# Splitting an expert's down matrix by rows instead of by columns

**Profile.** One profiled execution on the slowest core, in us unless ns is written; L12 is line 12 of the kernel. 1 busy time (PEld: TensorE's weight loads), 2 busy tenths in 40 slices (PEclk: granted clock), 3 DMA queues, 4 the chain that ended last, 5 costly groups with the idle time before them and its releaser, 6 DMA issues.

```text
span 1347.2 us, 20449 instructions
## 1 busy us (share of the span) xinstructions
PE 1132.6 (84%) x8602; PEld 760.2 (56%) x8602; DVE 412.2 (31%) x700; ACT 308.0 (23%) x534; POOL 51.0 (4%) x64
## 2 busy tenths in 40 slices
PE   8999999999999878769778966976796697779676
PEld 7999999999985445226333522633352252335223
DVE  6545666675443333003101300300130030013002
ACT  6445576684430100000000000000100000010000
POOL 1110011501000000000000000000000000000000
PEclk9999999999999888779776877977887798779768
DMA  9954554745668999999999999999999999999995
GB/s 314 283 187 139 174 166 148 243 133 185 254 248 323 423 422 421 419 420 420 424 423 423 423 423 420 420 422 423 423 423 423 422 418 420 422 425 422 423 422 236
DMA packets 120306, 471.64 MB, mean 350 GB/s; under 512 B 8547, under 2 KB 69569, under 8 KB 103361
## 3 DMA queue, kind: packets, MB, share of 16 engines
q1 hardware_dynamic: 120256, 470.94, 87.8%
HBM read 468.83 MB, written 2.10 MB: 350 GB/s over the span
## 4 chain that ended last, share of the span: by engine, by line
PE 48%; DMA 41%; SPq 5%; DVE 2%; ACT 2%; issue 1%; DVEq 0%; ACTq 0%
PE bank L1316 24%; DMA ring<-in_w_up 22%; DMA ring<-in_w_down 14%; PE bank L1531 6%; DMA ring<-in_w_gate 5%; SPq L372 5%; PE bank L1482 5%; PE bank L1495 4%; PE bank L1563 3%; PE bank L1546 3%; PE bank L1268 1%; PE bank L1335 1%; DMA x_acc<-in_x 1%; PE bank L1367 0%; PE bank L1439 0%
## 5 line engine op out<-in xcount | busy, mean ns | idle before, releaser
L1531 PE MATMUL bank<-ring,x_exp 128*32 128x512 f32 x2048 | 298.3, 720 | 151.5 <-DMA ring<-in_w_up 104.8
L1531 PEld LDWEIGHTS bank<-ring,x_exp 128*32 128x32 f32 x2048 | 63.0, 121 | 356.3 <-DMA ring<-in_w_up 152.1
L865 DVE TENSOR_TENSOR w_lo<-ring,w_hi 128x1024 fp32r<-128x1024 f32 x116 | 145.4, 1271 | 141.5 <-ACT w_hi L549 141.4
L1563 PE MATMUL bank<-ring,hidT 128*32 128x256 f32 x2048 | 169.9, 501 | 22.0 <-DVE hidT L1223 21.2
L1316 PE MATMUL bank<-hT_hi,w_hi 128*128 128x256 f32 x576 | 164.7, 286 | 1.8 <-DVE hT_lo L836 1.8
L1316 PE MATMUL bank<-hT_hi,w_lo 128*128 128x256 f32 x576 | 163.0, 283 | 0.0
L1316 PE MATMUL bank<-hT_lo,w_hi 128*128 128x256 f32 x576 | 163.0, 283 | 0.0
L549 ACT ACTIVATE w_hi<-ring 128x1024 fp32r<-128x1024 f32 x116 | 121.8, 1059 | 134.7 <-PE bank L1316 134.7
L1218 DVE COPY up_sb<-bank 128x512 f32<-128x512 f32 x32 | 22.1, 692 | 396.2 <-PE bank L1531 396.2
L1563 PEld LDWEIGHTS bank<-ring,hidT 128*32 128x32 f32 x2048 | 84.5, 143 | 96.2 <-issue 77.2
L1316 PEld LDWEIGHTS bank<-hT_hi,w_hi 128*128 128x128 f32 x576 | 110.5, 192 | 2.2 <-issue 2.0
(11 more groups left out here) (229 smaller groups left out, 1163.2 us busy)
## 6 DMA issues: line engine op xcount, KB each, us to landing
ring<-in_w_gate SPq DMA_DIRECT2D x64, 2048.0 KB, 27.3
ring<-in_w_up SPq DMA_DIRECT2D x64, 2048.0 KB, 25.0
ring<-in_w_down SPq DMA_DIRECT2D x64, 2048.0 KB, 34.6
ring<-in_w_in SPq DMA_DIRECT2D x21, 2048.0 KB, 9.1
ring<-in_w_out SPq DMA_DIRECT2D x8, 2048.0 KB, 8.3
x_acc<-in_x SPq DMA_DIRECT2D x4, 1024.0 KB, 8.6
out<-x_acc SPq DMA_DIRECT2D x8, 256.0 KB, 2.2
lru_w<-in_lru_wa SPq DMA_DIRECT2D x1, 384.0 KB, 3.8
```

The lines of the kernel that those rows point to most:

```text
L865: dve.tensor_tensor(w_lo[:, k].rearrange("p c n -> p (c n)"), src, w_hi[:, k].rearrange("p c n -> p (c n)").bitcast(F32), ALU.subtract).th ...
L1531: ins = pe.matmul(dst[SLOTS * j:SLOTS * (j + 1), :], x_exp[:, c, cols], weights[:, cc * F:(cc + 1) * F], start=(c < 4), stop=(c >= KC - 4))
L1563: ins = pe.matmul(b_down[h][SLOTS * n:SLOTS * (n + 1), 0:DB], hidT[:, f, :], weights[:, f * (D // 2) + n * DB:f * (D // 2) + (n + 1) * DB] ...
```

**Old kernel.**

- time, median of 3 runs: 1350.33 us (1348.47 to 1351.5)
- span of the profiled execution: 1347.2 us
- busy: PE / DVE / ACT / POOL: 84% / 31% / 23% / 4%
- read from HBM, written: 468.83 MB, 2.10 MB
- chain that ended last: PE 48%, DMA 41%
- gate and up products, L1531: 298.3 us busy; 151.5 us idle before them
- down products, L1563: 169.9 us busy; 22.0 us idle before them
- copies of the down product, ACT L763 / DVE L1230: 374 / 424 ns each for 32x256
- w_down, time from issue to landing: 34.6 us (median of 64 pieces of 2 MB)

**Computes.**

```python
def expert_block(args):
    xb, e = args                       # rows of the tokens that chose expert e
    hid = jax.nn.silu(xb @ w_gate[e]) * (xb @ w_up[e])   # w_gate, w_up: 2048 x 512
    return hid @ w_down[e]                               # w_down: 512 x 2048
...
y_pad = y_pad.reshape(rows, d) * gate_pad[:, None].astype(y_pad.dtype)
out = jax.ops.segment_sum(y_pad, tok_pad, num_segments=t + 1)[:t]
```

**Modification.** A piece of w_down is half of its rows: of the four rows that a partition holds, two, which lie in one run of 16 KB. Before, it was half of the columns of all four rows, four runs of 4 KB in each partition. The down product of an expert now gathers in one bank over both pieces, 512 columns to a strip, and is evicted once, after the second piece; the other bank falls away. TensorE waits once per expert for the eviction of the expert before, and `combine` starts when all outputs of the quad are written.

```diff
-        b_down = [bank[3], bank[4]]
+        b_down = bank[3]
...
-            return w_down_p[e][:, :, (i - 4) * (D // 2):(i - 3) * (D // 2)]
+            return w_down_p[e][:, (i - 4) * (FC // 2):(i - 3) * (FC // 2), :]
...
-        DB = D // 8
-
-        def y_cols(k, h, n):
-
-            return y_exp[SLOTS * k:SLOTS * (k + 1), (4 * h + n) * DB:(4 * h + n + 1) * DB]
+        DB = D // 4
+
+        def y_cols(k, n):
+
+            return y_exp[SLOTS * k:SLOTS * (k + 1), n * DB:(n + 1) * DB]
...
-                for h in range(2):
-                    act.wait_ge(piece_used, i * PARTS + (5 + h))
-                    for n in range(2):
-                        ins = act.activation(y_cols(k, h, n), b_down[h][SLOTS * n:SLOTS * (n + 1), 0:DB], ACT.Copy)
-                    ins.then_inc(y_out_act, 1)
+                act.wait_ge(piece_used, i * PARTS + 6)
+                for n in range(2):
+                    ins = act.activation(y_cols(k, n), b_down[SLOTS * n:SLOTS * (n + 1), :], ACT.Copy)
+                ins.then_inc(y_out_act, 1)
...
-                for h in range(2):
-                    dve.wait_ge(piece_used, i * PARTS + (5 + h))
-                    for n in range(2, 4):
-                        ins = dve.tensor_copy(y_cols(k, h, n), b_down[h][SLOTS * n:SLOTS * (n + 1), 0:DB])
-                    ins.then_inc(y_out_dve, 1)
+                dve.wait_ge(piece_used, i * PARTS + 6)
+                for n in range(2, 4):
+                    ins = dve.tensor_copy(y_cols(k, n), b_down[SLOTS * n:SLOTS * (n + 1), :])
+                ins.then_inc(y_out_dve, 1)
...
-            def outputs_written(q, k, h):
-
-                pe.wait_ge(y_out_act, q * (2 * QI) + (2 * k + h + 1))
-                pe.wait_ge(y_out_dve, q * (2 * QI) + (2 * k + h + 1))
+            def outputs_written(i):
+
+                pe.wait_ge(y_out_act, i)
+                pe.wait_ge(y_out_dve, i)
...
                 pe.wait_ge(hid_ready, i + 1)
+                if not first:
+
+                    outputs_written(i)
                 for h in range(2):
-                    if not first:
-
-                        pe.wait_ge(y_out_act, q * (2 * QI) + (2 * k + h - 1))
-                        pe.wait_ge(y_out_dve, q * (2 * QI) + (2 * k + h - 1))
                     weights = ring[place_of(k, 4 + h)]
                     pe.wait_ge(piece_in[place_of(k, 4 + h)], piece_count(q, k, 4 + h))
-                    for f in range(FC):
+                    for ff in range(FC // 2):
+                        f = h * (FC // 2) + ff
                         for n in range(4):
-                            ins = pe.matmul(b_down[h][SLOTS * n:SLOTS * (n + 1), 0:DB], hidT[:, f, :],
-                                            weights[:, f * (D // 2) + n * DB:f * (D // 2) + (n + 1) * DB],
+                            ins = pe.matmul(b_down[SLOTS * n:SLOTS * (n + 1), :], hidT[:, f, :],
+                                            weights[:, ff * D + n * DB:ff * D + (n + 1) * DB],
                                             start=(f == 0), stop=(f == FC - 1))
                     ins.then_inc(piece_used, 1)
+                if k == QI - 1 or further_quad:
+                    outputs_written(i + 1)
                 if k == QI - 1 and not further_quad:
-                    outputs_written(q, k, 0)
                     combine(q, 0)
-                if k == QI - 1 or further_quad:
-                    outputs_written(q, k, 1)
-                if k == QI - 1 and not further_quad:
                     combine(q, 1)
```

**Effect.** Change in run time: -0.98%.

| | before | after |
|---|---|---|
| time, median | 1349.49 us (4 runs, 1348.47 to 1351.5) | 1337.65 us (4 runs, 1335.24 to 1339.96) |
| span of the profiled execution | 1347.2 us | 1334.2 us |

After to before is 0.9902, 95% interval 0.9884 to 0.9919: by this ratio 13.2 us less (11 to 16); the two medians lie 11.8 us apart, the two spans 13.0. The time lies inside the range that was given, but the saving is about twice the 6.9 us that was forecast.

The account below looks back on a forecast made before the run. The prediction took the transfers of the experts' weights to bound the kernel from a third of the span on. 1350.3 - 8.4 (faster stream) + 1.5 (longer end) = 1343.4; it predicted 1343 us, range 1335 to 1351.

Parts of the forecast that it names:

- What bounds it: From a third of the span on, weight transfers bound the kernel; TensorE's and VectorE's work counts only where the stream has ended.
- Which transfers are slow: In each expert's 30 us, the slow third, about 406 GB/s for 10 us, fits w_down's two halves in 4 KB runs.
- The stream's new rate: Whole weight stream, some 890 us: 426 instead of 422 GB/s, saving 8.4 us; 14.5 us with 429, 3 us if mostly bookkeeping.
- catching up after the dip: In each expert's period, 429 GB/s for 20 us after 406 for 10; stretches of 426 lie between dips and catching up.
- The longer end: After the last down product: everything waits for one eviction of 512 columns, two copies of about 0.69 us, 1.5 us more.
- hidden at the other quads' ends: At each quad's end the same wait for the eviction costs nothing, since TensorE has slack there.
- The rival of the forecast, a ceiling of memory at 422 GB/s: Weight stream: 422 is memory's limit, not the packets'; no saving, longer end remains, 1352 us; slower was given 0.09.

**Why the prediction was right in direction and range, and too small in the saving.**

**The main cause.** After its first third the kernel is a stream of weights (371 of the experts' 402 MB) through 16 busy DMA engines, and its end is set by when the last of them lands. The record of each packet of that stream holds about 13 ns beside its bytes (163.6 ns for 4 KB, 314.1 for 8 KB, 615.0 for 16 KB), of which some 10 ns came out as time of the stream. Loading w_down in rows turns 64 packets of 4 KB per expert and DMA engine into 16 of 16 KB, the stream rises from 421.8 to 428.5 GB/s (253.09 and 257.07 MB in 600 us), and in the profiled executions the last piece of w_up lands 14.5 us earlier. With the transfers changed alone, and everything else as before, the kernel took 1337.07 us beside 1351.43.

**What bounds it: right.** The forecast was that the transfers bound the kernel from a third of the span on and that TensorE's and the copies' work counts only behind the last landing. With the down product changed alone, the ratio to before was 1.0007 (0.9995 to 1.0019).

**Which transfers are slow: right.** The dip of the rate in one third of each expert's period was put down to the two halves of w_down and their 4 KB runs. It vanished with them. A contiguous run in HBM is not enough: with w_down read in one run but written in four pieces of 4 KB, the kernel took 1351.08 us.

**The stream's new rate: the step that failed.** The forecast took 426 GB/s as the ceiling from one window of 2.5 us with a DMA share of 1.00, held the 429 of the 20 us of gate and up pieces for catching up after the dip, and so came to a saving of 8.4 us. The new rate was 428.5, the DMA's saving about 14 us: 421.8 to 428.5 GB/s shortens some 890 us of streaming by 13.8 us. The forecast had named 14.5 us as what 429 would bring. That the last landing moved by just 14.5 us is in part luck, since among the traces with 4 KB packets that landing itself differs by 2 us. In windows filled with 16 KB packets, 2.5 us hold about 65; such a window reads in steps of 6.55 GB/s, 419, 426 or 433, and can't tell 426 from 428.5. The trace of before had the answer: the whole microseconds from 500 to 1300 us in which only packets of 16 KB started moved 428 GB/s, those with only packets of 4 KB 409. So the 429 of the gate and up pieces was their rate, and there was next to no catching up to take off.

**The sum by packets.** 48 packets fewer on each engine, 32 experts, 13.1 ns: 20.1 us of engine time. Not all of it is time of the stream, since the records of neighbouring packets overlap a little: the busy share from 600 to 1200 us was 101.3% with 4 KB packets and 100.6% after, and 0.7% of 890 us is 6.2 us. 20.1 less 6.2 is 13.9, close to the 13.8 from the rates. Taken from the rates alone, a packet more cost the stream 9.6 ns. What the overlap is stays open.

**The longer end: right in size.** 1.5 us were forecast for the eviction that the combine now waits for. From the landing of the last w_up to the end it was 26.9 us before and 28.4 after; the combine starts 1.7 us behind the down product, where it had followed at once. The medians of the runs can't resolve it. That the same wait would be hidden at the other quads' ends was right too: in the kernel after TensorE waited 11.9 us in seven such places between 440 and 1300 us, and the stream kept its 428 GB/s.

**The rival of the forecast, a ceiling of memory at 422 GB/s,** which would have made the kernel slower by the longer end, did not hold: the same memory gave 428.

The Trainium skill, "DMA: Bandwidth & Descriptors", Specifications, gives 512 B as the least transfer for line rate. The trace agrees only roughly: 4 KB packets moved 25.0 GB/s per engine by their records (4096 B in 163.6 ns), 16 KB packets 26.6. In "Bandwidth" the same page of the Trainium skill has about 10.5 ns per packet as the floor of a 4 KB transfer of 64 packets, issued from GpSimd. No run here has such packets; the 13.1 ns are what a record of 4 KB or more holds beside its bytes, issued from SyncE, and the two are of one order only.

**What to carry to other kernels.**

Where a kernel is bound by a saturated stream, cut the tiles so that each partition's piece is one long run on both sides: with a third of the bytes going from 4 KB to 16 KB packets the stream gained 1.57%, and with 8 KB two thirds of that. For the size of such a gain, read the rate of the pieces that already have the wanted form over a window of many packets, and not the highest or the steadiest of short windows. The durations of single packets gave too much here: 20.1 us by their records, against some 14 that the stream gained. A change of the work behind the stream (banks, evictions) then only counts in the tail, where this one cost 1.5 us.

**What the runs showed of the hardware that was not expected.**

A DMA instruction on SyncE can be held for long while the engines stay busy. With 4 KB packets the w_gate piece that followed w_down took 12.59 us to issue, and up to 15.8 us; with 8 KB and 16 KB packets mostly 0.33 us. No cost of it shows: the DMA share was 1.01 with it too, and TensorE sat 151.5 us before the gate and up products with it and 150.8 us without. The time from issue to landing moved, 27.3 us for w_gate before and 31.7 after, since pieces were issued earlier. What holds it the runs do not show.

The time of a 4 KB packet stayed the same to the tenth of a nanosecond whether the 4 KB were cut on the HBM side (163.6 ns) or only on the SBUF side (163.6 ns).
